# The expert stage of a hybrid RWKV-7 / DeltaNet / mixture-of-experts step in another blocking: 32-row blocks in one sequence, four products side by side

## The chip, the cores and the metric

The kernel runs on one core of a Trainium2 chip. A time is the device time of one execution in microseconds (us). Engines have the profile's names: PE (TensorE, matrix products; PEld its weight loads), DVE (VectorE), ACT (ScalarE), POOL (GpSimd), SP (SyncE, which here only issues DMAs). The core has 16 DMA engines, shared by all queues. Everything is float32; a trace shows each float32 product as two weight loads and two matmuls, a transpose as one of each.

## The reference, cut to what matters

One inference step over 640 tokens (128 context, 512 latent) of width 1024: modulated norm, token mixing (RWKV-7 heads and chunked Gated DeltaNet), output projection, and then a mixture of 32 experts, of which each token takes two. The change lies in this last part.

```
N_EXPERTS = 32 (4 groups of 8);  TOP_K = 2;  D_MODEL = 1024;  D_EXPERT = 512

grp_p = softmax(x @ router_group_w + b);  p_grp, grp = top_k(grp_p, 1)
in_grp = logits of the experts of that group; p_in, idx_in = top_k(softmax(in_grp), 2)
gate = p_grp * p_in / sum(p_in);  expert = grp * 8 + idx_in
... # the 1280 (token, expert) pairs are sorted by expert and padded to blocks
def expert_block(args):
    xi, e = args
    return (silu(xi @ wg[e]) * (xi @ wu[e])) @ wd[e]
out[token] += yb * gate           # then x + g2 * out, and a final RMSNorm
```

An expert has three matrices of 2 MB: gate and up (1024 x 512), down (512 x 1024). With the reference's inputs the router gives the 32 experts 41, 50, 93, 26, 38, 28, 47, 157, 69, 26, 55, 23, 18, 28, 47, 56, 20, 14, 3, 17, 26, 22, 29, 25, 16, 34, 38, 40, 53, 74, 31 and 36 rows. The size of the padded blocks is free: padding rows are never read back.

## The kernel before, in words

The program is written out engine by engine, with semaphores between the engines; the order of the work is the order of the code. The stages before the experts (projections, convolution, the two scans, output projection, routing) are not touched, except for the last vector instructions of the routing, which turn the counts into block numbers.

**Blocks and lanes.** The pairs of an expert are padded to blocks of `BT = 64` rows, so 37 blocks here. Even experts are lane 0, odd ones lane 1. Each engine runs a loop of 35 passes over `j`, in each pass one block of lane 0 and one of lane 1, each inside an `If(j < n_blocks[u])`. Lane 0 has 18 blocks, lane 1 has 19; the other passes only compare and jump.

**One block on PE** (L1068 to L1088). Gate and up products: the 64 token rows, transposed, are the stationary operand (128 x 64), the weights are moved through, 256 columns at a time; two products stand side by side in PE's columns (`ps[...][BT*h:BT*(h+1)]`, h = 0, 1), so the block's result lies in 128 partitions. Then PE transposes the rows of the lane's next block (L1052), the hidden vector h (L1081), and does the down product (L1088), again two side by side. ACT applies Silu to the gate product (L1652, a table load before each), copies the transposed rows (L1640) and, when DVE has copied the result to SBUF (L2227), stores it to `expert_rows` in HBM with two DMAs (L1658). DVE multiplies by the up product (L2220) and copies the transposed h (L2223). POOL gathers the rows of a later block by an indirect DMA (L1235, L1238).

**Weights.** Each lane has one home for gate, up and down. SP (L454 to L463) waits until the lane's previous block has finished with a matrix and then issues the next load into it; if the next block is of the same expert (`other` is 0), the DMA is issued with a false condition and moves nothing. SP walks through the blocks in order, so a load waits for every load listed before it.

**After the loop** POOL gathers the results of both experts of each token from `expert_rows` (L1264, ten indirect DMAs, in order of token tile), ACT scales the first (L1664), DVE adds the second and applies the gain, the residual and the final norm (L2235 to L2250), and SP stores the output (L468).

## Time and profile before

| | us |
|---|---|
| median of 3 runs | 1908.06 (1906.23 to 1910.07) |
| the profiled execution | 1907.05 |
| its span (first to last instruction) | 1905.2 |
| PE busy | 1526.3 (80%) |
| DVE busy | 674.6 (35%) |
| ACT busy | 579.7 (30%) |
| POOL busy | 223.5 (12%) |
| queue of SP's DMAs (q1) | 281.48 MB, 39.1% of the 16 engines' span |

The page divides the span into 40 slices of 47.6 us. The first 26 are the mixing and the routing; the expert loop is from slice 27 on, 1287 to 1857 us, and the last 48 us are the gathers, the final norm and the stores. The groups that this change touches are L1073 (gate and up products, 303.4 us busy), L1088 (down products, 135.2), L1052 (row transposes, 42.7), L1652 (37 table loads of 1283 ns and 37 Silus), L2220, L2223 and L2227. PEclk is the granted clock of TensorE as a share of 2.4 GHz; where it is 0.5 the clock is at its lower level, 1.2 GHz.

### The profile page before, as it was taken

Reading aid. Unit: us, or ns where it says so; the run is one execution under the profiler, and the core shown is the slowest. Engines: PE = TensorE matmul, PEld = TensorE weight load, DVE = VectorE, ACT = ScalarE, POOL = GpSimd, SP = SyncE. Lnnn points to the kernel's source line nnn. Section 1 sums busy time; section 2 is a strip of 40 time slices with the busy share of each in tenths; the row PEclk is TensorE's granted clock in tenths of the full one; section 3 lists DMA queues with packets and bytes.
Section 4 is the critical chain, followed back from the end, with each engine's and each line's share of the span. In section 5 each row is a group of like instructions: output and inputs, shape, how many; then the busy total and the mean of one; then the engine's idle time right before and its main releaser. Section 6 shows DMA issues by size and latency. Waiting matters only on the chain.

```text
span 1905.2 us, 35421 instructions
## 1 busy us (share of the span) xinstructions
PE 1526.3 (80%) x13964; PEld 1031.6 (54%) x13964; DVE 674.6 (35%) x1612; ACT 579.7 (30%) x1389; POOL 223.5 (12%) x389
## 2 busy tenths in 40 slices
PE   4999999969998589888985577629989888878880
PEld 2655566458877377777774333325545444444440
DVE  3000160136654577677775465220101000000005
ACT  3000124645554455555552121201111111111113
POOL 1000000021111422232220000021000000000001
PEclk9999998979999799999998778659999988899895
DMA  9433308600000000000002101428998999999964
GB/s 355 120 118 135 131 2 282 203 12 24 2 2 2 6 2 2 2 11 2 3 20 99 69 12 73 191 56 312 387 348 297 397 408 402 397 391 397 402 226 171
DMA packets 96490, 308.33 MB, mean 162 GB/s; under 512 B 25647, under 2 KB 47407, under 8 KB 79858
## 3 DMA queue, kind: packets, MB, share of 16 engines
q1 hardware_dynamic: 80950, 281.48, 39.1%
q0 software_dynamic: 4880, 15.48, 2.4%
q10 hardware_dynamic: 10544, 9.72, 1.6%
q8 instruction: 86, 1.41, 0.3%
q14 instruction: 30, 0.25, 0.0%
HBM read 303.49 MB, written 34.63 MB: 177 GB/s over the span
## 4 chain that ended last, share of the span: by engine, by line
PE 31%; DMA 19%; DVE 10%; issue 2%; ACT 2%; POOL 1%; ACTq 0%; DVEq 0%; SPq 0%; POOLq 0%
DMA fm<-in_expert_up 16%; PE ps L1073 9%; PE ps L1018 4%; PE ps L1088 3%; PE ps L609 3%; PE ps L618 2%; PE ps L824 2%; PE ps L862 1%; DVE ring L1808 1%; DMA x<-in_x_sample 1%; PE ps L1027 1%; PE ps L872 1%; DVE ring L1827 1%; PE ps L1052 1%; DVE x L1949 1%
## 5 line engine op out<-in xcount | busy, mean ns | idle before, releaser
L533 PE MATMUL ps<-hT,ring 128*128 128x320 f32 x704 | 197.5, 441 | 8.4 <-ACT hT L1285 5.5
L533 PEld LDWEIGHTS ps<-hT,ring 128*128 128x128 f32 x704 | 135.7, 194 | 75.5 <-issue 18.5
L1073 PE MATMUL ps<-fm,vz 128*64 128x256 f32 x1152 | 149.6, 421 | 31.9 <-DMA fm<-in_expert_up 28.2
L1073 PE MATMUL ps<-ring,vz 128*64 128x256 f32 x1216 | 153.8, 413 | 26.3 <-DMA ring<-in_expert_up 26.3
L1372 ACT COPY ring<-ps 64x256 f32<-64x256 f32 x300 | 109.9, 366 | 191.5 <-PE ps L609 187.8
L1073 PEld LDWEIGHTS ps<-ring,vz 128*64 128x64 f32 x1216 | 95.9, 149 | 89.2 <-DMA ring<-in_expert_up 31.8
L1073 PEld LDWEIGHTS ps<-fm,vz 128*64 128x64 f32 x1152 | 92.4, 152 | 93.5 <-DMA fm<-in_expert_up 33.2
L2220 DVE TENSOR_TENSOR vz<-vz,ps 128x256 f32<-128x256 f32 x37 | 15.6, 421 | 354.8 <-PE ps L1073 354.8
L1808 DVE COPY_PREDICATED ring<-tab,ps 128x256 f32<-128x256 int32 x150 | 66.8, 445 | 172.8 <-PE ps L618 172.8
L1652 ACT ACT_TABLE_LOAD x37 | 47.5, 1283 | 243.4 <-issue 243.4
L618 PE MATMUL ps<-ring 128*64 128x64 f32 x2400 | 105.4, 232 | 14.4 <-ACT ring L1372 14.4
L609 PE MATMUL ps<-ring 128*64 128x64 f32 x2400 | 104.5, 231 | 15.3 <-DVE ring L1808 5.9
L618 PEld LDWEIGHTS ps<-ring 128*64 128x64 f32 x2400 | 84.5, 141 | 42.7 <-ACT ring L1372 32.3
L1640 ACT COPY vz<-ps 128x512 f32<-128x512 f32 x39 | 22.8, 585 | 277.4 <-PE ps L1052 277.4
L609 PEld LDWEIGHTS ps<-ring 128*64 128x64 f32 x2400 | 84.8, 141 | 37.8 <-DVE ring L1808 10.5
L586 PE MATMUL ps<-ring,hT 128*128 128x512 f32 (+1 forms) x240 | 87.3, 520 | 0.8 <-PE ps L533 0.5
L1018 PE MATMUL ps<-ring,fm 128*128 128x512 f32 x160 | 79.2, 659 | 3.3 <-DVE scr L2161 3.3
L1088 PE MATMUL ps<-fm,modk 128*64 128x512 f32 x304 | 69.4, 598 | 13.8 <-DVE modk L2223 11.9
L2227 DVE COPY vz<-ps 128x512 f32<-128x512 f32 x37 | 25.6, 691 | 149.7 <-PE ps L1088 149.7
L1088 PE MATMUL ps<-hT,modk 128*64 128x512 f32 x288 | 65.8, 598 | 12.7 <-DVE modk L2223 12.7
L1052 PE MATMUL ps<-tab,vz 64*128 64x64 f32 x312 | 42.7, 279 | 33.0 <-DMA vz<-h_rows,gi 33.0
L586 PEld LDWEIGHTS ps<-ring,hT 128*128 128x128 f32 x240 | 45.8, 226 | 38.2 <-issue 36.9
(365 smaller groups left out, 2373.3 us busy)
## 6 DMA issues: line engine op xcount, KB each, us to landing
ring<-in_expert_gate SPq DMA_DIRECT2D x19, 2048.0 KB
ring<-in_expert_up SPq DMA_DIRECT2D x19, 2048.0 KB
fm<-in_expert_down SPq DMA_DIRECT2D x19, 2048.0 KB
fm<-in_expert_gate SPq DMA_DIRECT2D x18, 2048.0 KB
fm<-in_expert_up SPq DMA_DIRECT2D x18, 2048.0 KB
hT<-in_expert_down SPq DMA_DIRECT2D x18, 2048.0 KB
expert_rows<-scr SPq DMA_DIRECT2D x1, 18432.0 KB, 61.2
x<-in_ada_w SPq DMA_DIRECT2D x8, 2048.0 KB, 11.0
```

The source lines that it names most:

```text
L533: m = nc.tensor.matmul(ps[2 * (job % 2) + g][:, 0:HALF], ring[:, u, k, P * ct:P * (ct + 1)], hT[:, k, HALF * g:HALF * (g + 1)], start=k == ...
L586: m = nc.tensor.matmul(ps[4 + q % 4][:, 0:nc_], hT[:, k, P * t:P * (t + 1)], ring[:, u, k, 0:nc_], start=k == 0, stop=k == KD - 1)
L609: i = nc.tensor.matmul(ps[0][RD * h:RD * (h + 1), RD * s_:RD * (s_ + 1)], lower[par][:, s_, RD * h:RD * (h + 1)], r_x[par][:, s_, :], star ...
L618: i = nc.tensor.matmul(ps[1][RD * h:RD * (h + 1), RD * s_:RD * (s_ + 1)], r_xt[par][:, s_, :], r_y[:, s_, RD * h:RD * (h + 1)], start=True ...
L824: i = nc.tensor.matmul(ps[(2, 6)[d] + hh][:, 256 * half:256 * (half + 1)], r_bk[m % 2][rows, half, f, d, :], r_ar[m % 2][rows, f, d, :], s ...
L1018: m = nc.tensor.matmul(ps[3 + b][:, :], oT[:, k, :], wout[:, k, 512 * b:512 * (b + 1)], start=k == 0, stop=k == KD - 1)
L1052: m = nc.tensor.transpose(ps[u][:, BT * k:BT * (k + 1)], e_x[u][:, k, :], ident[0:BT, 0:BT])
L1073: m = nc.tensor.matmul(ps[2 + 2 * i + u][BT * h:BT * (h + 1), 0:256], e_xT[u][:, k, :], w_[:, k, 256 * h:256 * (h + 1)], start=k == 0, sto ...
L1088: m = nc.tensor.matmul(ps[6 + u][BT * h:BT * (h + 1), :], e_hT[u][:, n % 2, n // 2, :], wd[:, n, 512 * h:512 * (h + 1)], start=n == 0, sto ...
L1372: then(nc.scalar.copy(r_y[rows, :, rows], ps[0][rows, 0:256].rearrange("p (s n) -> p s n", n=RD)), f"y{k}_{it}")
L1652: nc.scalar.activation(e_h[u], ps[2 + u][:, 0:256], ACT.Silu).then_inc(*S.tick("silu"))
L1808: then(nc.vector.copy_predicated(four(r_x[par]), mask_half(k), ps[1][:, 0:256].rearrange("p (d s n) -> p d s n", d=2, s=2)), f"x{k}_{it}")
```

## The change

Blocks have 32 rows instead of 64. All blocks stand in one sequence, by expert, and the loop takes two of them a pass (`PAIRS` = 36 passes; 54 blocks here). A product of a block has a stationary operand of 128 x 32 and 128 moving columns (gate, up) or 256 (down), and four of them stand side by side in PE's columns. The two weight homes remain, now chosen by the expert's parity: PE reads the expert of a block from SBUF and jumps to one of two copies of the block's code; SP issues exactly one load per matrix and expert, when the last block of the expert two before has finished with that matrix (`ended`). The transposition of h is one instead of two. The result, in four groups of 32 partitions, is copied by four DVE instructions into 32 rows of 1024 and stored by one DMA of 4 KB a row. The down matrix is loaded in four runs of 4 KB per partition instead of two of 8 KB. The area of padded results that is zeroed early in the kernel shrinks from 4608 to 2432 rows.

```diff
-BT = 64
-LANES = 2
+BT = 32
+QT = P // BT
+HOMES = 2
+PAIRS = (NE + (2 * TOK - NE) // BT) // 2 + 1
+NB = 2 * PAIRS + 4
...
-            down_dram = A["expert_down"].rearrange("l e (h q c) n -> q (l e) h (c n)", h=2, c=2)
+            down_dram = A["expert_down"].rearrange("l e (h q) n -> q (l e) h n", h=QT)
...
-            with sp.Fori(1, NBL - 1) as j:
-                for u in range(LANES):
-                    M = s_moe[u]
-                    with sp.If(j < n_blocks[u]):
-                        e = sp.value_load(eb_i[0:1, bass.ds(j + u * NBL, 1)], min_val=0, max_val=LE - 1)
-                        other = sp.value_load(eb_i[0:1, bass.ds(j + (NB + u * NBL), 1)], min_val=0, max_val=1)
-                        for i in range(2):
-                            sp.wait_ge(*M.pe.at(("gate", "up")[i], j, 1))
-                            sp.dma_start(e_home[u][i], w_dram[i][:, bass.ds(e * LANES + u, 1), :].rearrange("p e n -> p (e n)"), cond=other).then_inc((ga_in, up_in)[i][u], 16)
-                        sp.wait_ge(*M.pe.at("down", j, 1))
-                        sp.dma_start(down_home[u], down_dram[:, bass.ds(e * LANES + u, 1)].rearrange("p e h n -> p (e h) n"), cond=other).then_inc(dn_in[u], 16)
+            with sp.Fori(1, NE // HOMES) as i:
+                for u in range(HOMES):
+                    ended = sp.value_load(pend_i[0:1, bass.ds(i * HOMES + (u - HOMES), 1)], min_val=1, max_val=2 * PAIRS - 1)
+                    for n in range(2):
+                        sp.wait_ge(*s_moe.pe.at(("gate", "up")[n], ended, 1))
+                        sp.dma_start(e_home[u][n], w_dram[n][:, bass.ds(i * HOMES + u, 1), :].rearrange("p e n -> p (e n)")).then_inc((ga_in, up_in)[n][u], 16)
+                    sp.wait_ge(*s_moe.pe.at("down", ended, 1))
+                    sp.dma_start(e_w[u][2], down_dram[:, bass.ds(i * HOMES + u, 1)].rearrange("p e h n -> p (e h) n")).then_inc(dn_in[u], 16)
...
+            def block_pe(i, b, p, u, loads):
+                S.begin(b)
+                wg, wu, wd = e_w[u]
+                pe.wait_ge(*M.act.at("xT", b, 1))
+                for n, w_ in enumerate((wg, wu)):
+                    pe.wait_ge((ga_in, up_in)[n][u], loads)
+                    for k in range(KD):
+                        for q in range(QT):
+                            m = nc.tensor.matmul(ps[2 + 2 * n + p][BT * q:BT * (q + 1), 0:P], e_xT[p][:, k, :], w_[:, k, P * q:P * (q + 1)], start=k == 0, stop=k == KD - 1)
+                    m.then_inc(*S.tick(("gate", "up")[n]))
...
+            with pe.Fori(0, PAIRS) as i:
+                for p in range(2):
+                    b = i * 2 + p
+                    expert = pe.value_load(eb_i[0:1, bass.ds(i * 2 + p, 1)], min_val=0, max_val=NE)
+                    home = pe.snap((expert & 1) + (expert >> 5) * 2)
+                    loads = pe.snap((expert >> 1) * 16 + 16)
+                    with pe.If(home < 1):
+                        block_pe(i, b, p, 0, loads)
+                    pe.end_ifs()
+                    other = pe.snap(((expert + 1) & 1) + (expert >> 5) * 2)
+                    with pe.If(other < 1):
+                        block_pe(i, b, p, 1, loads)
                     pe.end_ifs()
...
-                        act.wait_ge(*M.dve.at("y", j))
-                        for h in range(2):
-                            act.dma_start(yd[bass.ds((j + u * NBL) * BT, BT), 512 * h:512 * (h + 1)], e_y[u][BT * h:BT * (h + 1), :]).then_inc(y_out[u], 16)
+                        act.wait_ge(*M.dve.at("y", b))
+                        act.dma_start(yd[bass.ds(i * (2 * BT) + p * BT, BT), :], e_y[p]).then_inc(y_out[p], 16)
...
-                        nc.vector.tensor_copy(e_y[u], ps[6 + u][:, :]).then_inc(*S.tick("y"))
+                        for q in range(QT):
+                            nc.vector.tensor_copy(e_y[p][:, 2 * P * q:2 * P * (q + 1)], ps[6 + p][BT * q:BT * (q + 1), 0:2 * P]).then_inc(*S.tick("y"))
```

PE's order at the head of a block. `ps` is PSUM, `fm` and `ring` hold weights, `vz` holds the rows, `gi` the table of experts by block; ISA and REGISTER_ALU are register and semaphore instructions. Before, lane 0:

```order
L1065 COMPARE_AND_BRANCH
L1067 ISA
L1068 ISA [waits moe0_act]
L1070 ISA [waits moe0_dve]
L1073 MATMUL ps2<-fm,vz 64x256 [waits ga0_in]
L1073 MATMUL ps2<-fm,vz 64x256 x15
L1073 MATMUL ps4<-fm,vz 64x256 [waits up0_in]
L1073 MATMUL ps4<-fm,vz 64x256 x15
```

And in the changed kernel, the first of four copies of a block (its own line numbers):

```order
L1079 TENSOR_LOAD gi
L1079 ISA x2
L1082 REGISTER_ALU
L1082 ISA
L1082 COMPARE_AND_BRANCH
L1056 ISA
L1058 ISA [waits moe_act]
L1061 MATMUL ps2<-fm,vz 32x128 [waits ga0_in]
L1061 MATMUL ps2<-fm,vz 32x128 x31
L1061 MATMUL ps4<-fm,vz 32x128 [waits up0_in]
L1061 MATMUL ps4<-fm,vz 32x128 x31
```

A register load from SBUF now stands ahead of each block, and twice as many products, of half the rows and half the columns, make one block.

DVE's order in a block (`modk` and `vz` are SBUF tiles). Before:

```order
L2220 TENSOR_TENSOR vz<-vz,ps 128x256 [waits moe0_pe]
L2221 REGISTER_ALU
L2223 COPY modk<-ps 128x256 [waits moe0_pe]
L2224 REGISTER_ALU
L2225 ISA [waits moe0_pe]
L2227 COPY vz<-ps 128x512 [waits y0_out]
```

In the changed kernel:

```order
L2211 TENSOR_TENSOR vz<-vz,ps 128x128 [waits moe_pe]
L2212 REGISTER_ALU
L2214 COPY vz<-ps 128x128 [waits moe_pe]
L2215 REGISTER_ALU
L2216 ISA [waits moe_pe]
L2219 COPY vz<-ps 32x256 [waits y0_out]
L2219 COPY vz<-ps 32x256 x3
```

The first two instructions work on half the columns; the one copy of the result has become four.

ACT's order in a block, before:

```order
L1652 ACT_TABLE_LOAD
L1652 ACTIVATE vz<-ps 128x256 [waits moe0_pe]
L1653 REGISTER_ALU
L1640 COPY vz<-ps 128x512 [waits moe0_pe]
L1656 ISA
L1658 ISA [waits moe0_dve]
L1658 DMA expert_rows<-vz 64x512
L1658 ISA
L1658 DMA expert_rows<-vz 64x512
```

In the changed kernel:

```order
L1651 ACT_TABLE_LOAD
L1651 ACTIVATE vz<-ps 128x128 [waits moe_pe]
L1652 REGISTER_ALU
L1639 COPY vz<-ps 128x256 [waits moe_pe]
L1655 ISA
L1656 ISA [waits moe_dve]
L1656 DMA expert_rows<-vz 32x1024
```

The places are the same; one DMA is gone, and the Silu of the next block still stands behind the wait for DVE's copies of this one.

## Rows read from the trace of the kernel before

**Rows 1.** The page, DMA throughput in 40 slices of 47.6 us.

```profile
GB/s 355 120 118 135 131 2 282 203 12 24 2 2 2 6 2 2 2 11 2 3 20 99 69 12 73 191 56 312 387 348 297 397 408 402 397 391 397 402 226 171
```

**Rows 2.** The chain of waits at the loop's end: start us, us, what.

```profile
1786.79 28.94 DMA fm<-in_expert_up
...
1833.73 12.63 DMA ring<-in_expert_up
...
1853.81 3.67 PE ps L1088 x16
```

**Rows 3.** Busy time by stretch: engines (x instructions), PEclk, DMA share, GB/s.

```profile
1296.00:1424.00 128.00, 116.10 (x860) 67.46 (x858) 15.21 (x30) 20.84 (x28) 10.97 (x20) 1.00 0.99 381
1426.00:1440.00 14.00, 13.30 (x105) 8.03 (x102) 1.53 (x3) 3.90 (x5) 1.09 (x2) 1.00 0.18 48
1820.00:1832.00 12.00, 11.30 (x86) 6.62 (x84) 1.54 (x3) 2.25 (x3) 0.00 (x0) 1.00 0.23 43
```

**Rows 4.** DMA queues, 1287 to 1847 us: packets, MB, share of 16 engines.

```profile
q1 hardware_dynamic: 16638, 187.55, 85.2%
q0 software_dynamic: 2960, 9.70, 5.4%
q10 hardware_dynamic: 5665, 9.31, 4.7%
q8 instruction: 2, 0.03, 0.0%
```

**Rows 5.** SP's first weight load of the loop: start us, us, line, DMA.

```profile
1294.21 0.36 SPq L460 DMA_DIRECT2D fm<-in_expert_gate  x1
```

**Rows 6.** The timeline, the first products and a later block: start us, us, engine, line.

```profile
1287.28 10.06 PE L1073 MATMUL ps<-fm,vz 128*64 128x256 f32 x64 [1.41 <-ACT vz L1640]
...
1302.98 7.08 PE L1073 MATMUL ps<-ring,vz 128*64 128x256 f32 x64
...
1303.41 0.69 DVE L2227 COPY vz<-ps 128x512 f32<-128x512 f32 x1 [4.04 <-PE ps L1088]
1304.28 1.23 ACTq L1658 DMA_DIRECT2D expert_rows<-vz  x2
1305.69 1.28 ACT L1652 ACT_TABLE_LOAD   x1 [6.61 <-issue]
...
1309.99 1.09 PE L1052 MATMUL ps<-tab,vz 64*128 64x64 f32 x8
...
1311.02 0.51 PE L1081 MATMUL ps<-tab,vz 128*128 128x128 f32 x2
...
1312.22 3.65 PE L1088 MATMUL ps<-fm,modk 128*64 128x512 f32 x16 [0.70 <-DVE modk L2223]
```

**Rows 7.** Groups by line: operation, xcount, busy us, mean ns, idle before.

```profile
L2223 DVE COPY modk<-ps 128x256 f32<-128x256 f32 x37 | 15.7, 424 | 38.1 <-PE ps L1081 38.1
L1652 ACT ACTIVATE vz<-ps 128x256 f32<-128x256 f32 x37 | 14.2, 383 | 8.0 <-PE ps L1073 7.6
```

**Rows 8.** Line L492, a product with 32 stationary columns: ns min/median/max, first and last start.

```profile
L492 PE MATMUL ps<-x,scr x16: 592/592/617, 56.7 to 58.1; 128*32 128x512 f32 x16
```

**Rows 9.** A dense stretch of small products in the scans (columns as in rows 3).

```profile
685.00:687.00 2.00, 2.00 (x59) 1.85 (x57) 1.15 (x3) 0.23 (x2) 0.00 (x0) 1.00 0.00 0
```

**Rows 10.** The end: the timeline, start us, us, engine, line, operation.

```profile
1858.59 1.21 ACTq L1658 DMA_DIRECT2D expert_rows<-vz  x2
...
1862.39 0.96 POOL L1264 DMA_INDIRECT fm<-expert_rows,gi  x1 [25.45 <-DMA expert_rows<-vz]
...
1871.62 1.28 ACT L1664 ACT_TABLE_LOAD   x1 [18.23 <-issue]
```

**Rows 11.** DMA queues, 20 to 36 us, loads in runs of 2 KB.

```profile
q1 hardware_dynamic: 3064, 6.18, 104.8%
```

**Rows 12.** DMA queues, 1047 to 1057 us, loads in runs of 4 KB.

```profile
q1 hardware_dynamic: 967, 3.09, 78.4%
```

**Rows 13.** DMA issues of the loop: xcount, median us to landing.

```profile
vz<-h_rows,gi POOLq DMA_INDIRECT x37, 9.1
```

More of the change, by code:

```diff
@@ L1646, in _ @@
-            with act.Fori(0, NBL - 1) as j:
-                for u in range(LANES):
-                    M, S = s_moe[u], s_moe[u].act
-                    S.begin(j)
-                    with act.If(j < n_blocks[u]):
-                        act.wait_ge(*M.pe.at("gate", j))
-                        nc.scalar.activation(e_h[u], ps[2 + u][:, 0:256], ACT.Silu).then_inc(*S.tick("silu"))
-                        act.wait_ge(*M.pe.at("xT", j))
+            act.wait_ge(*s_route.dve.at("pend"))
+            n_blocks = act.value_load(pend_i[0:1, NE - 1:NE], min_val=1, max_val=2 * PAIRS - 1)
@@ new lines, in rows_act @@
+            def rows_act(p):
+                return nc.scalar.copy(e_xT[p], ps[p][:, 0:KD * BT].rearrange("p (k n) -> p k n", n=BT))
+            act.wait_ge(*s_first.pe.at("xT"))
+            rows_act(0).then_inc(*s_first.act.tick("xT"))
+            M, S = s_moe, s_moe.act
+            act.sem_inc(*S.open())
+            with act.Fori(0, PAIRS) as i:
+                for p in range(2):
+                    b = i * 2 + p
+                    with act.If(b < n_blocks):
+                        S.begin(b)
+                        act.wait_ge(*M.pe.at("gate", b))
+                        nc.scalar.activation(e_h[p], ps[2 + p][:, 0:P], ACT.Silu).then_inc(*S.tick("silu"))
+                        act.wait_ge(*M.pe.at("xT", b))
@@ L2209, in _ @@
[L2209 to L2218 removed]
+            then(nc.vector.tensor_copy(pend_i, pend), "pend")
@@ new lines, in _ @@
+            then(nc.vector.tensor_tensor(big_block, pend.unsqueeze(1).to_broadcast([P, NB, NE]), b3(tab[:, T_BIOTA:T_BIOTA + NB], NE), ALU.is_le))
+            then(nc.vector.tensor_reduce(ebf, big_block, AX.X, ALU.add))
+            then(nc.vector.tensor_copy(eb_i, ebf), "eb")
+            n_blocks = dve.value_load(pend_i[0:1, NE - 1:NE], min_val=1, max_val=2 * PAIRS - 1)
+            M, S = s_moe, s_moe.dve
+            dve.sem_inc(*S.open())
+            for p in range(2):
+                dve.sem_inc(y_out[p], 16)
```

207 lines of the change are left out of this document (79 added, 128 removed).

## The prediction

> **What bounds the kernel now.** I read the slices of the page first: up to slice 26 the DMAs are mostly idle and nothing there is touched; from slice 28 to 38 they move about 400 GB/s [rows 1]. The chain of waits agrees: late in the loop it holds a wait of 29 us for up weights, and expert 31's up weights, 12.6 us, are what the last block waits for [rows 2]. So the loop is bound by the weight stream, not by PE. The stretches show where it is not: from 1426 to 1440 and from 1820 to 1832 the DMA share is 0.18 and 0.23 [rows 3]. There both homes are held by experts with several blocks, PE works flat out and no load may start. That is 14 x 0.82 = 11.5 and 12 x 0.77 = 9.2 us of idle stream, 20.7 us. Experts 0 and 1 are in SBUF when the loop starts; the first load after that is issued at 1294.21 [rows 5] and flows from about 1296.
>
> The weights of expert 31 land at 1833.73 + 12.63 = 1846.4, and PE ends at 1853.81 + 3.67 = 1857.5 [rows 2]. The path to the end is then: first load at 1296, stream time, stream gaps, the last blocks, the tail. I price the change on each.
>
> **Blocks.** From the row counts: 37 blocks of 64, 54 of 32. Of 32 rows the experts have 2 2 3 1 2 1 2 5 3 1 2 1 1 1 2 2 1 1 1 1 1 1 1 1 1 2 2 2 2 3 1 2 blocks. The 32 experts are loaded once each, before (the 30 in the loop are 188.7 MB, SP's queue moved 187.55 [rows 4]) and after.
>
> **The time of a block, t.** It decides how large the gaps get. Before, when nothing is waited for: 7.0 us gate and up, 1.0 row transposes, 0.5 transposes of h, 0.7 waiting for the copy, 3.65 down less 0.2 of overlap, 12.7 in all [rows 6]. Two paths compete after.
>
> PE's own: gate and up is 64 products, 128 matmuls. Before, 64 matmuls take 7.0 us, 109 ns each, for 256 columns with two side by side; half the columns and four side by side give 27 ns, so 3.5 us. That four do run side by side is shown by L492: 16 matmuls of 592 ns each, with 32 stationary columns, start within 1.4 us of one another [rows 8]. What the rows do not show is 128 of them at 27 ns; the densest stretch of small ones has 59 in 2 us, 34 ns, with waits among them [rows 9]. So 3.5 to 4.4 us. Row transposes: still eight weight loads of 128 columns, about 1.0. One transpose of h 0.3, wait for its copy 0.6, down 32 matmuls of 53 ns and the last one's end, 1.85. Sum 7.2 to 8.2 us. The register load and the jumps per block I cost at nothing, since the sequencer can do them while the down product runs (1.85 us where it had 3.65); without that cover they add what rival A says.
>
> The way round through DVE and ACT, from one down product's end to the next: 0.26 to DVE, four copies of 256 columns at 424 ns [rows 7] = 1.70 (one of 0.69 before), 0.18 to ACT, one DMA issue 0.5 (two took 1.23), 0.18, table load 1.28 [rows 6], Silu of 128 columns 0.28 (383 ns for 256), then DVE's product, PE's transpose, DVE's copy with their hand-overs 0.15+0.29+0.12+0.3+0.16+0.29+0.12 = 1.43, down 1.85. Sum 7.7 us. Before it was far shorter than PE's path; now they are level. I take t = 7.65 (bounds 7.2 and 9.0). The gathers have two blocks, 15.3 us, less about 1.3 us on POOL; they land 9.1 us after their issue [rows 13], so they stay hidden.
>
> **The stream.** Gathers and stores move 54 x 32 = 1728 rows instead of 37 x 64 = 2368, 27% less. Their shares were 5.4% and 4.7% of 560 us [rows 4], 30.2 and 26.3 us; 27% of it is -15.3 us. Down weights come in runs of 4 KB instead of 8. Per unit of share, 4 KB runs moved 3.09/(0.784 x 10 us) = 394 GB/s [rows 12], the weights of the loop 187.55/(0.852 x 560) = 393 [rows 4], runs of 2 KB 6.18/(1.048 x 16) = 369 [rows 11]. So between 0 and 67 MB x (1/369 - 1/393) = +11 us; I take +4. Stream: -11.3 us.
>
> **The start.** The first transposes wait for one gather instead of two; the loop's products, which began at 1287.28 [rows 6], start about 3 us sooner (a second gather issue of 0.9 and a second set of transposes and copy of 2), near 1284.5. But the load of expert 2 must wait for the gate product of expert 0's second block: 1284.5 + 7.65 + 3 (the loop's first products took 10.06 us instead of 7.08 before too [rows 6]) + 1.8 = 1297, flowing at 1299. +3 us.
>
> **The gaps.** With 16 us of stream an expert and 0.5 us a block of rows: expert 7 (5 blocks) gets its last weights 10.6 us after its first; its first block ends at 12.6, the fifth's gate product at 12.6 + 3 x 7.65 + 1.8 = 37.3, and the load of expert 9 flows at 39. Until then the stream has 10.6 + 16 + 3 = 29.7 us of work: gap 9.3. Expert 8 (3 blocks) follows at 43.2; its third gate product is done at 60.3, the load of expert 10 flows at 62, expert 9's and rows are through at 57.7: gap 4.3. Expert 2 (3 blocks) gives about 2. Expert 29 (3) gives none, 23.8 us against 28.6 of work. Experts of two blocks need 2t = 15.3 us against 16 + 1 of stream: none. Sum 15.6 instead of 20.7, -5 us. Here the finer blocks help: expert 31's load no longer stands behind a block of lane 0 (its up weights were issued at 1833.73 [rows 2], after the stream had run dry).
>
> **The end of the loop.** Sum so far -11.3 + 3 - 5 = -13.3: the up weights of expert 31, which landed at 1846.4, land at 1833.1, down 5.3 later, first block done 1.85 after, second 7.65 + 0.5 for the clock: 1848.4, against 1857.5. -9.1 us, since expert 31 has two blocks now.
>
> **The tail.** Four copies +1.0, one store less -0.7. Then ACT: its last issue ends at 1858.59 + 1.21 = 1859.80, yet L1664's table load starts at 1871.62 and ends 1.28 later [rows 10], 13.1 us in all. In between stand the 35 - 19 = 16 empty passes of its loop, 11.8 us or 0.74 each. After, 36 passes less 27 leave 9, a little dearer, 7.5 us; with the table load 8.9. Then the first two gathers (the first was issued 2.6 us after ACT's last issue [rows 10], the second 1.3 later, and they take an estimated 5 to 6 to land, less than the loop's 9.1 since the queues are empty) are level with it, 9 to 10 us. So -3 to -4, net -2.9.
>
> **Costed at nothing.** The larger comparisons of the routing (some +0.5 us on DVE before the scatter) against a token table of half the length to read; the second table, of experts by block, is hidden by POOL's ten scatters; the shorter zeroing lies hundreds of us ahead of any reader. Without cover, 1 us at most either way.
>
> **Sum.** -9.1 - 2.9 = -12.0 on the profiled 1907.05: 1895. The median of the runs is 1.0 above that execution, so 1896.
>
> **Rivals.**
> A, slower: t is 9.0 and not 7.65. If matmuls come at 34 ns, PE's path is 8.2, and if the register load, three comparisons and jumps no longer hide behind the short down product, a pass of register work like ACT's 0.74 us comes on top: 9.0. Each us of t adds about 4 to expert 9's gap, 2 to the next, 6 to the time at which expert 2 lets go, and 1 for the last block, 13 in all. The point from which it decides is t = 8.6; at 9.0 it is +17.5, and the experts with two blocks reach the stream's pace: 1913. For it: nothing in the trace has 128 small matmuls in a row. Against: in the old block the pieces of [rows 6] add up to the 12.7 us from one block to the next, so the jump cost nothing.
>
> B, slower: PE's instructions. Its loop was 2 x 180 matmuls and weight loads, now 4 x 338 = 1352; each block jumps over a copy of 340. In the old loop only two packets moved on the instruction queue in 560 us [rows 4], so it stayed resident. If the new one doesn't, each block waits for a fetch, and the shortest way through a DMA in the rows, from the end of a store's issue to the gather that waits for it, is 2.6 us [rows 10]: t about 10.2, so 2.55 x 13 = 33 us of gaps and last block, and some 3 us more for several of the twelve experts of two blocks (20.4 against 17), +50: 1946. Decides from 1 us a fetch. The Trainium skill (Runtime: NRT & Kernel Launch, Instruction fetch mechanics) speaks for it: a taken branch to a target outside the two-page window forces a fetch before execution goes on; by that rule alone the sum is this rival's. The same section gives PE room for 2048 instructions, by which the sum stays as it is. The trace agrees with the latter as far as it goes, two packets in 37 blocks.
>
> C, hardly any gain: the 4 KB runs cost as 2 KB ones (+7 over my +4) and the gaps do not shrink: 1904 to 1907. For it: the stream's throughput isn't steady, 381 GB/s from 1296 to 1424 [rows 3] and 391 to 408 later [rows 1].
>
> D: the change doesn't do what it says, only two products run side by side. Gate and up stay 7 us, t = 11.2, PE bound: 1960 and more. Against: rows 8.
>
> **How the numbers follow.** 0.2% of this kernel, 3.8 us, is what can be told from no change. Forecast 0.55, own range 1886 to 1903. C 0.12 (0.03 still faster, 0.09 same). A 0.18 (0.03 same, 0.15 slower). B 0.12 and D 0.03, slower. So faster 0.58, same 0.12, slower 0.30. The range 1884 to 1926 leaves out B, D and a little on either side.
>
> **What would show it.** Right: gate and up of a block in 3.5 to 4.4 us and blocks of expert 7 about 7.7 us apart; ACT's table load about 2.4 us after each down product; 54 Silus; q0 and q10 moving 7.1 and 6.8 MB; DMA share near 1 from 1299 on, with idle stretches of about 9 and 4 us after expert 8's load; 9 empty passes before ACT's last group. Wrong: q8 packets throughout the loop (B); PE idle between down and gate with weights landed (A); a stream longer than 522 us for the same bytes (C).

## The result

The changed kernel takes 1902.72 us (median of 20 runs, 1894.52 to 1908.38), the kernel before 1908.04 (20 runs on the same chips, 1902.17 to 1913.38). The ratio is 0.9969, 95% interval 0.9959 to 0.9979: 5.9 us faster, surely faster, by less than half of what was forecast. The profiled execution took 1901.8 us with a span of 1899.9, which is 5.3 us less than the span before (1905.2). All differences below are between these two profiled executions, unless a ratio is given.

The page of the changed kernel, cut to what is compared with [rows 1]; the slices are 47.5 us:

```profile
span 1899.9 us, 47999 instructions
...
GB/s 354 113 116 132 147 2 266 33 12 24 2 2 2 6 2 2 2 11 3 2 21 66 102 12 35 203 72 182 342 406 245 359 409 401 408 408 402 397 319 171
```

The loop is bound by the stream of weights as before: 400 GB/s in most slices from 28 on. The hole of slice 30 (counted from 0) is there too, and deeper: 245 GB/s, where it was 297. A hole is a stretch in which the stream of weights stands still, because no load may start.

The stretches at the holes (columns as in [rows 3], with which they compare):

```profile
1320.80:1326.70 5.90, 5.12 (x149) 4.13 (x153) 1.81 (x5) 1.01 (x1) 0.88 (x1) 1.00 0.25 61
1344.80:1351.20 6.40, 5.08 (x148) 4.10 (x152) 1.72 (x5) 1.34 (x2) 0.87 (x1) 1.00 0.20 49
...
1436.60:1452.60 16.00, 13.31 (x331) 10.63 (x330) 4.50 (x12) 3.42 (x6) 2.11 (x4) 1.00 0.13 34
1472.00:1477.20 5.20, 3.97 (x132) 3.42 (x128) 1.67 (x4) 1.39 (x2) 0.29 (x1) 1.00 0.23 60
```

Length times the idle share, as the forecast counted it, gives 4.4 + 5.1 + 13.9 + 4.0 = 27.4 us of idle stream in four holes (before experts 3, 4, 9 and 10), where there were 20.7 in two.

DMA queues, 1287 to 1847 us, the window and the columns of [rows 4]:

```profile
q1 hardware_dynamic: 24480, 188.75, 85.0%
q0 software_dynamic: 2592, 7.08, 4.0%
q10 hardware_dynamic: 2496, 6.82, 3.4%
q8 instruction: 6, 0.10, 0.1%
```

Gathers and stores took 7.4% of 560 us where they took 10.1%, -15.1 us, and more weights went through in a slightly smaller share. Six packets of code moved, where two did.

The chain of waits over the loop's first blocks (start us, us, what; "issue" is time in which TensorE's own instructions other than products run):

```profile
1284.41 1.10 PE ps L1044 x8
...
1285.92 2.00 issue
1287.92 5.12 PE ps L1061 x128
...
1298.63 0.75 issue
...
1306.10 6.96 issue
1313.06 6.18 PE ps L1061 x128
...
1323.51 3.70 PE ps L1061 x128
...
1328.96 1.93 PE ps L1073 x32
1330.89 0.44 issue
1331.33 3.70 PE ps L1061 x128
...
1336.95 1.93 PE ps L1073 x32
```

The steady block is at the bottom: gate and up 3.70 us for 128 matmuls, 29 ns each, so four strips do run side by side; down 1.93. From down to down it takes 7.99 us (1328.96 to 1336.95). Three things were not in the forecast: 2.00 us of TensorE's control ahead of the first product, a stop of 6.96 us ahead of the third block, and 0.44 us of control between blocks. After every second block, where the loop's end and two more comparisons are passed, it is longer, as TensorE's timeline shows (start us, us; in brackets the idle time before):

```profile
1348.05 3.70 PE L1061 MATMUL ps<-fm,vz 128*32 128x128 f32 x128 [1.22 <-issue]
```

And the chain at the end, to compare with [rows 2] and [rows 10]:

```profile
1828.46 15.19 DMA fm<-in_expert_down
...
1843.78 3.62 PE ps L1073 x32
1847.40 3.49 PE ps L1061 x128
...
1853.20 2.85 PE ps L1073 x32
...
1862.30 5.29 DMA fm<-expert_rows,gi
...
1867.61 1.16 ACT fm L1662
```

The last weights land near 1843.6, and TensorE ends at 1856.05, where it ended at 1857.5: only some 1.4 us of the 9.1 that were forecast. After it ACT's first product of the final part starts at 1867.61, 11.6 us behind TensorE's end instead of 15.4 (1871.62 + 1.28 = 1872.90 against 1857.5), and it waits for the gather, not for empty passes.

### The profile page after: what moved, and what is told of

The parts are those of the page before. It is cut to its first block, busy times and chain, and to the rows that moved or that the text cites. A ratio compares the mean times of both kernels' runs of the same rounds, so it can differ in the third digit from the quotient of the medians.

```text
span 1899.9 us, 47999 instructions
## 1 busy us (share of the span) xinstructions
PE 1464.2 (77%) x19752; PEld 1085.1 (57%) x19753; DVE 742.3 (39%) x1820; ACT 600.1 (32%) x1439; POOL 242.7 (13%) x425
## 4 chain that ended last, share of the span: by engine, by line
PE 32%; DMA 15%; DVE 10%; issue 4%; ACT 2%; POOL 1%; DVEq 0%; SPq 0%; POOLq 0%; ACTq 0%
PE ps L1061 8%; DMA ring<-in_expert_up 7%; PE ps L1012 4%; PE ps L1073 4%; DMA fm<-in_expert_up 4%; PE ps L603 3%; PE ps L612 2%; PE ps L818 2%; PE ps L1044 2%; DMA hT<-in_expert_down 2%; PE ps L856 1%; DMA x<-in_x_sample 1%; DVE ring L1806 1%; PE ps L1021 1%; PE ps L866 1%
## 5 line engine op out<-in xcount | busy, mean ns | idle before, releaser
L1651 ACT ACT_TABLE_LOAD x54 | 69.3, 1283 | 293.4 <-DVE vz L2219 293.3
L1061 PE MATMUL ps<-fm,vz 128*32 128x128 f32 x3456 | 121.2, 305 | 52.4 <-DMA fm<-in_expert_gate 19.1
L1061 PE MATMUL ps<-ring,vz 128*32 128x128 f32 x3456 | 116.2, 298 | 57.2 <-issue 28.0
L2219 DVE COPY vz<-ps 32x256 f32<-32x256 f32 x216 | 90.3, 418 | 149.2 <-PE ps L1073 144.2
L1061 PEld LDWEIGHTS ps<-fm,vz 128*32 128x32 f32 x3456 | 108.3, 123 | 70.4 <-issue 23.7
L1061 PEld LDWEIGHTS ps<-ring,vz 128*32 128x32 f32 x3456 | 105.4, 121 | 74.3 <-issue 37.8
L603 PE MATMUL ps<-ring 128*64 128x64 f32 x2400 | 104.4, 231 | 15.5 <-DVE ring L1806 5.9
L1044 PE MATMUL ps<-tab,vz 32*128 32x32 f32 x440 | 58.7, 275 | 32.7 <-DMA vz<-h_rows,gi 32.7
L1044 PEld LDWEIGHTS ps<-tab,vz 32*128 32x128 f32 x440 | 52.5, 197 | 45.2 <-DMA vz<-h_rows,gi 32.9
L1639 ACT COPY vz<-ps 128x256 f32<-128x256 f32 x55 | 20.5, 372 | 181.8 <-PE ps L1044 181.8
L1073 PE MATMUL ps<-fm,vz 128*32 128x256 f32 x864 | 60.4, 427 | 17.1 <-DVE vz L2214 10.5
L1073 PE MATMUL ps<-hT,vz 128*32 128x256 f32 x864 | 59.8, 423 | 15.9 <-DVE vz L2214 10.4
```

The source lines that it names most:

```text
L603: i = nc.tensor.matmul(ps[0][RD * h:RD * (h + 1), RD * s_:RD * (s_ + 1)], lower[par][:, s_, RD * h:RD * (h + 1)], r_x[par][:, s_, :], star ...
L1044: m = nc.tensor.transpose(ps[p][:, BT * k:BT * (k + 1)], e_x[p][:, k, :], ident[0:BT, 0:BT])
L1061: m = nc.tensor.matmul(ps[2 + 2 * n + p][BT * q:BT * (q + 1), 0:P], e_xT[p][:, k, :], w_[:, k, P * q:P * (q + 1)], start=k == 0, stop=k == ...
L1073: m = nc.tensor.matmul(ps[6 + p][BT * q:BT * (q + 1), 0:2 * P], e_hT[p][:, n, :], wd[:, n, 2 * P * q:2 * P * (q + 1)], start=n == 0, stop= ...
L1651: nc.scalar.activation(e_h[p], ps[2 + p][:, 0:P], ACT.Silu).then_inc(*S.tick("silu"))
L2219: nc.vector.tensor_copy(e_y[p][:, 2 * P * q:2 * P * (q + 1)], ps[6 + p][BT * q:BT * (q + 1), 0:2 * P]).then_inc(*S.tick("y"))
```

## The experiments

All ratios are to the kernel before, timed beside it; the changed kernel's is 0.9969. A distance to the changed kernel is the difference of the ratios times 1908 us. By the intervals such a distance is known to 2 to 4 us.

### Two loops of equal length hold a block

Theory 1 said that two loops hold a block at the same length, so that neither alone can be shortened with profit. **early_load** moves TensorE's look-up:

```
 rows_pe(1 - p, 0, KD).then_inc(*S.tick("xT"))
...
+look_up(1 - p, i * 2 + (p + 1))   # value_load of the next expert, home, other, loads into registers
 pe.wait_ge(*M.dve.at("h", b))
...
-expert = pe.value_load(eb_i[0:1, bass.ds(i * 2 + p, 1)], min_val=0, max_val=NE)
-home = pe.snap((expert & 1) + (expert >> 5) * 2)
+home = pe.snap(turn[p][0], min_val=0, max_val=3)
```

> The changed kernel, with TensorE's look-up of the next block (its load of the expert's number from SBUF and the three register values made from it) moved from behind the down product to the wait for h in the middle of the block before, where TensorE has nothing to do. Theory 1 (the missing 7 us are block time and the first pass): in the changed kernel a block is held by two loops of about equal length, TensorE with its control between blocks (7.8 to 8.65 us) and ACT with DVE (7.96 us from one down product to the next). This run shortens only the first of them, by the 0.9 us of load and arithmetic: block time from about 8.1 to 7.96 us, 13 us per us of block time as forecast, and 1 us or more at the loop's start, where that control stood on the path: 1 to 4 us faster than the changed kernel (about 1900). Theory 2 (TensorE's control alone is what holds a block): blocks of 7.4 us and 9 us or more gained, about 1893. Rival (block time is covered by the stream of weights wherever it matters): no change beyond 1 us.

Measured: 1903.71 us, 0.9967 [0.9953, 0.9981], level with the changed kernel (0.4 us faster by the ratios), where 1 to 4 us were expected. The timeline (start us, us, engine, line) shows the second loop bare, from one down product's start to the next:

```profile
1325.08 1.93 PE L1086 MATMUL ps<-fm,vz 128*32 128x256 f32 x32 [0.49 <-DVE vz L2226]
...
1327.29 1.76 DVE L2231 COPY vz<-ps 32x256 f32<-32x256 f32 x4 [2.26 <-PE ps L1086]
1329.23 0.32 ACTq L1668 DMA_DIRECT2D expert_rows<-vz  x1
1330.02 1.28 ACT L1663 ACT_TABLE_LOAD   x1 [5.77 <-DVE vz L2231]
...
1331.31 0.28 ACT L1663 ACTIVATE vz<-ps 128x128 f32<-128x128 f32 x1
...
1331.83 0.29 DVE L2223 TENSOR_TENSOR vz<-vz,ps 128x128 f32<-128x128 f32 x1 [2.78 <-ACT vz L1663]
...
1332.71 0.29 DVE L2226 COPY vz<-ps 128x128 f32<-128x128 f32 x1 [0.60 <-PE ps L1081]
...
1333.06 3.36 PE L1086 MATMUL ps<-hT,vz 128*32 128x256 f32 x32 [0.49 <-DVE vz L2226]
```

It takes 7.98 us: the down product, four copies, the store's issue, the table load that stands behind it in ACT's order, Silu, and the way back. The last row shows something else: this down product takes 3.36 us and not 1.93. I come back to it.

**late_store** breaks that second loop and leaves the first:

```
                         rows_act(1 - p).then_inc(*S.tick("xT"))
-                        act.wait_ge(*M.dve.at("y", b))
-                        act.dma_start(yd[bass.ds(i * (2 * BT) + p * BT, BT), :], e_y[p]).then_inc(y_out[p], 16)
                     act.end_ifs()
+                    with act.If(b < n_blocks + 1):
+                        act.wait_ge(*M.dve.at("y", b, 1))
+                        act.dma_start(yd[bass.ds(i * (2 * BT) + p * BT, BT), :], e_y[1 - p]).then_inc(y_out[1 - p], 16)
+                    act.end_ifs()
...                 # the places of the rows are shifted by one block to match
```

> The changed kernel, with the store of a block's result issued by ACT only after Silu and the copy of rows of the block after it, so that the table load ahead of Silu and Silu itself no longer stand behind DVE's four copies of y. (The slots are shifted by one block, so that block 0 stores a spare row block.) Theory 1: the loop over ACT and DVE falls from 7.96 to below 7.4 us, but TensorE's control between blocks still stands and gives 7.8 to 8.65: block time hardly moves, 0 to 2 us faster than the changed kernel. Theory 2 (the loop over ACT and DVE alone holds a block): 5 us or more faster. Rival (block time is covered by the stream): no change.

Measured: 1904.93 us, 0.9974 [0.9963, 0.9984]: no gain, 1 us above the changed kernel and within the noise of it. Its blocks, where nothing else is waited for, still come 8.0 to 8.8 us apart.

**both** joins the two edits.

> Both edits at once: the early look-up and the late store. Theory 1: neither loop is left, a block falls to what the chain gate, up, h, transpose, copy, down needs on TensorE, about 7.4 us; 0.7 us less at 13 us of time per us of block, and 1 us at the start: 8 to 10 us faster than the changed kernel, about 1893, which is more than the sum of the two single edits. If one of the two loops alone holds the block, this run equals the single edit that breaks that loop. Rival (covered by the stream): within 1 us of the changed kernel.

Measured: 1893.40 us, 0.9910 [0.9891, 0.9929]: 11 us faster than the changed kernel, where the single edits gave nothing. This fits two loops of the same length, of which both must be broken before a block gets shorter. For the late store the case is clean; the early look-up changed one thing more, the granted clock, to which I come below. With both edits TensorE's timeline has no pause between down and gate, and blocks 7.52 us apart where the clock is at its upper level:

```profile
1351.73 1.93 PE L1086 MATMUL ps<-hT,vz 128*32 128x256 f32 x32 [0.49 <-DVE vz L2227]
1353.48 3.68 PE L1071 MATMUL ps<-ring,vz 128*32 128x128 f32 x128
...
1359.25 1.93 PE L1086 MATMUL ps<-fm,vz 128*32 128x256 f32 x32 [0.49 <-DVE vz L2227]
```

The rival, block time covered by the stream, falls. 11 us, less 1 to 2 us at the start, for some 0.6 to 0.8 us of block time make 11 to 17 us per us; the forecast's 13 lies within this.

### The stop in the first pass

**warm_pass** runs TensorE's loop once with every block left out, in the time in which TensorE waits for the first rows:

```
+pe.reg_mov(passes, 1)
+pe.reg_mov(skip, 2)
+with pe.Fori(0, 2) as lap:
+    with pe.Fori(0, pe.snap(passes, min_val=1, max_val=PAIRS)) as i:
...                 # the four bodies as before; home and other are raised by skip, so no body runs in lap 0
+    with pe.If(lap < 1):
...                 # first rows, as before
+        pe.reg_mov(passes, PAIRS)
+        pe.reg_mov(skip, 0)
```

> The changed kernel, with one pass of TensorE's loop run ahead with every block left out, in the 30 us in which TensorE waits for the first rows: it only jumps past the four bodies. Theory 1: the stop of 5.36 us at a jump in the first pass is the one-time loading of code; with the jumps made once before, it is gone, expert 2's loads leave some 3 us and expert 3's some 5 to 7 us earlier, and since the stream's later pauses are set by TensorE's progress the whole end moves with it: 5 to 7 us faster than the changed kernel, about 1897. The six packets of code on the queue that carried them stand before the first rows. Rival (the stop is hidden, because the pause before expert 9 comes out of rows per expert and is merely filled later): the pause before expert 9 grows by what the first one loses and the time moves by under 1 us.

Measured: 1894.35 us, 0.9922 [0.9905, 0.9940]: 9 us faster than the changed kernel, more than expected. In the trace four jumps of 2.8 to 5.6 us stand between 1264 and 1283 us, in idle time, and five of the six packets of code with them (the sixth at 1284.56, still ahead of the first row transposes at 1286.85). The chain of the first blocks, to compare with the 6.96 above:

```profile
1297.71 1.93 PE ps L1069 x32
1299.65 0.61 issue
...
1305.72 1.93 PE ps L1069 x32
1307.65 1.61 issue
1309.26 3.70 PE ps L1057 x128
```

Between down products 2 and 3 the changed kernel takes 16.8 us (1304.17 to 1320.99) and this one 9.0 (1305.72 to 1314.71). So the stop cost 7.8 us once: 5.4 at the jump itself and, behind it, a gate product of 6.18 us instead of 3.70. Between the first and the second down product it takes 8.0 us instead of 9.4, since the pause of 0.75 us in the gate product is gone too. Together that is 9.2 us, about what the run gained. The rival said that the later hole before expert 9 would swallow it. It did not grow (15.5 us without a packet of weights against 16.1).

Of the first two holes only the one before expert 3 is gone. The one before expert 4 stays, 5.5 us without a packet of weights (1339.4 to 1344.8) against 6.5 (1344.7 to 1351.2); in all_three below, with shorter blocks as well, it is gone too.

**all_three** has early look-up, late store and the jump-only pass.

> The changed kernel with the early look-up, the late store and the jump-only pass together. Theory 1: what the run with the first two gained (10 us: blocks of 7.5 us instead of about 8.1) and what the run with the third gained (9 us: the 7.8 us stop of the first pass) are different stretches of TensorE's time and add up, since both move the same progress that sets when the weights of experts 3, 9 and 10 can be loaded: 16 to 19 us faster than the changed kernel, 1885 to 1888, pauses of the weight stream of about 15 us in all. Rival (both fill the same pauses of the stream): no faster than the better of the two, about 1893.

Measured: 1889.93 us, 0.9896 [0.9878, 0.9913]: 14 us faster than the changed kernel, short of the 16 to 19 expected; the interval overlaps that of both (11 us), so the timing alone does not prove a sum. The traces do. In the profiled executions the last weights land, counted from the first row transposes, 558.8 us later in the changed kernel, 550.8 in both, 548.7 in warm_pass and 542.9 here. Alone the edits bring the landing forward by 8.0 and 10.1 us, together by 15.8, of a sum of 18.1. Two of the four holes are gone. Of the rest these are the first hole and what stands before it:

```profile
1296.00:1425.00 129.00, 108.35 (x2526) 88.44 (x2518) 33.49 (x89) 28.02 (x44) 15.27 (x29) 0.92 0.97 371
1425.20:1438.50 13.30, 11.88 (x318) 9.90 (x322) 4.21 (x11) 3.82 (x6) 2.11 (x4) 1.00 0.16 39
```

### Is the slope 13?

**slow_ring** makes DVE's four copies twice, the first time into unused space:

```
                         for q in range(QT):
+                            nc.vector.tensor_copy(modf[0:BT, 2 * P * q:2 * P * (q + 1)], ps[6 + p][BT * q:BT * (q + 1), 0:2 * P]).then_inc(*S.tick("y"))
+                        for q in range(QT):
```

> The changed kernel, with DVE's four copies of a block's result made twice (once into unused space, then as before), which adds 1.76 us to the loop over ACT and DVE and nothing to TensorE's. Theory 1: that loop was 7.96 us, so blocks go to 9.7 us where weights are there, 1.6 us above the changed kernel's 8.1; at the forecast's 13 us of time per us of block time that is 21 us: 1924 plus or minus 4. Rival (the forecast's slope was too large, since most blocks wait for weights): under 10 us slower, which would also say that block time can't have cost the missing 7 us.

Measured: 1969.23 us, 1.0303 [1.0284, 1.0322]: 64 us slower than the changed kernel, three times the expectation. The direction holds, the size fails. The chain late in the loop shows the first reason:

```profile
1856.32 2.92 PE ps L1073 x32
...
1867.07 3.41 PE ps L1073 x32
...
1878.06 3.42 PE ps L1073 x32
```

The blocks take 10.8 to 11.4 us (the next down products start at 1889.43 and 1900.67), where the added copies alone explain 9.54, the shortest step found. The down product takes 3.4 us for 1.93: the granted clock was 0.82 from 1290 to 1480 us, where the changed kernel has 0.94. The five blocks of expert 7 take 55.1 us between two loads, 11.0 each, where they took 41.7, 8.3 each: not 1.6 us a block were added, but 2.7.

The second reason is that holes grow where there were none. The weights' packets pause at the four old holes for 7.5, 12.5, 34.2 and 14.9 us, where they paused for 6.0, 6.5, 16.1 and 5.3. That is 35 us more for 2.7 us a block, 13 per us, the forecast's slope. Two new pauses, 4.4 and 13.4 us, stand before experts 30 and 31, behind experts 25 to 28 with two blocks and 29 with three; at 11 us a block two blocks need 22 us, against some 17 us of stream an expert. The forecast's rival A had said that this begins at a block of 9.0; the expectation here used the slope of the old holes alone. Some 8 us more stand between the last landing and TensorE's end, 20.4 us where there were 12.9.

### The clock, and the size of the code

Why did early_load gain nothing at all, where its start alone was 1 us earlier? In it about every second down product ran slow. This is a stretch with one of them:

```profile
1333.40:1336.80 3.40, 3.40 (x44) 1.94 (x40) 0.13 (x1) 0.00 (x0) 0.30 (x1) 0.50 0.97 399
```

The granted clock is 0.50, that is 1.2 instead of 2.4 GHz, after TensorE had waited 0.76 us for h and 0.49 for hT in the block. Two kernels were to fill these waits with 20 or 8, and 12, small products:

```
+def keep_busy(p, n):
+    for r in range(n):
+        q = r % QT
+        nc.tensor.matmul(ps[5 - p][BT * q:BT * (q + 1), 256:256 + P], ident[:, 0:BT], ident, start=True, stop=True)
...                 # called ahead of the waits for h and hT
```

> The kernel with the early look-up alone, plus 32 small matmuls a block that compute nothing that is used (the identity times the identity into a free part of PSUM), 20 in TensorE's wait for h and 12 in its wait for hT, some 0.9 us of work in waits of 0.8 and 0.5 us. In the run with the early look-up alone the loop over ACT and DVE took 7.98 us a block, but about every second down product ran at the granted clock of a half (3.36 us instead of 1.93), blocks of 9.2 us, 37.5 us at half clock up to 1480 us against 20.5 in the changed kernel. Theory 1 (the gain of the early look-up was eaten by the lower clock that TensorE is granted when its waits lie together in one place): with the waits filled, blocks are 7.98 us in a row, the half-clock stretches up to 1480 us shrink to below 20 us and this run is 2 to 5 us faster than the early look-up alone. Rival (the lower clock is not tied to these waits): half-clock stretches as before, no gain or a loss of up to 2 us from filler that overruns a wait.

> The kernel with early look-up, late store and jump-only pass together, plus 8 and 12 such matmuls in the two waits of a block. There blocks of 7.5 us already came in a row where weights were there, with little wait left to fill; the half-clock stretches fell where TensorE waits for weights, which the filler does not cover. Theory 1: no change beyond 2 us against the three edits without filler (ratio to the kernel before about 0.990). Rival (any filler raises the clock): the half-clock time of 1490 to 1750 us falls and the run is 3 us or more faster.

Measured: 2577.36 us, 1.3503 [1.3472, 1.3534], and 2547.65 us, 1.3338 [1.3299, 1.3378]. Neither theory had this. The chain of early_filled:

```profile
1509.26 7.89 issue
...
1527.99 13.84 issue
```

and its instruction queue from 1287 to 1847 us, where the changed kernel moved 6 packets:

```profile
q8 instruction: 127, 2.08, 1.8%
```

This is rival B of the forecast, made real: the code no longer stays. A block of the changed kernel is some 360 records on TensorE and its queue, 338 of them matmuls and weight loads; the filler adds 128 of these in early_filled and 80 in all_filled. Counted by records, the loop with its four bodies has some 1400 instructions in the changed kernel, 1920 and 1730 in these two. Somewhere between 1400 and 1730 the loop ceases to stay, and then the jumps around a block cost 8 to 14 us in the chain above. Of this the Trainium skill (Runtime: NRT & Kernel Launch, Instruction fetch mechanics) says that a taken branch beyond a window of two pages forces a fetch, and that TensorE has room for 2048 instructions. Neither holds here as it stands: bodies of 338 matmuls and weight loads were jumped over for 500 us without a packet, and a loop of some 1730, by its records, did not stay.

So the clock's question was put again with few instructions, one unused product of 512 columns and one of 256:

```
+def keep_busy(p, n):
+    nc.tensor.matmul(ps[5 - p][:, 0:n], ident, tab[:, 0:n], start=True, stop=True)
```

> The two kernels with filler took 2577 and 2548 us: their loops on TensorE, some 1900 and 1730 instructions long by their records, were loaded again in every pass, jumps of 3 to 7.5 us all along, so they say nothing on the clock. This is the same question with few instructions: the early look-up alone, plus one product of the identity with 512 columns of a table in TensorE's wait for h and one with 256 columns in its wait for hT; what they compute is not used. That is 16 to 32 instructions in the loop. The code should stay where it is after the first pass (90 packets of code as in the changed kernel). Theory 1 (the early look-up's gain was eaten by half-clock stretches, since TensorE's waits lie together): blocks of 7.98 us in a row instead of every second one at 9.2, half-clock time up to 1480 us from 37.5 to below 20 us, 2 to 5 us faster than the early look-up alone (ratio to the kernel before 0.994 to 0.996). Rival (the clock is not tied to these waits): as the early look-up alone, 0.997.

> Early look-up, late store and jump-only pass together, with one unused product of 256 columns in TensorE's wait for hT. Theory 1: blocks there already follow at 7.5 us where weights are there, and the clock falls where TensorE waits for weights, which this doesn't fill: within 2 us of the three edits alone (ratio 0.990). Rival (any filler helps the clock): 3 us or more faster.

Measured: early_busy 1902.07 us, 0.9958 [0.9943, 0.9972]; all_busy 1886.15 us, 0.9866 [0.9849, 0.9884]. The stretch from 1290 to 1480 us of early_load, then of early_busy (two kernels, columns as in [rows 3]):

```profile
1290.00:1480.00 190.00, 157.82 (x3470) 126.22 (x3466) 45.61 (x122) 39.02 (x61) 22.15 (x42) 0.90 0.79 302
```

```profile
1290.00:1480.00 190.00, 173.43 (x3522) 131.73 (x3525) 45.35 (x122) 39.02 (x61) 22.14 (x42) 0.96 0.80 303
```

The clock goes from 0.90 to 0.96, the blocks of 9.2 us are gone, and the half-clock time in this stretch falls from 37 to 17 us, as theory 1 had it. But the filler overran the waits, so blocks came 8.2 to 8.4 us apart and not 7.98, and the gain, 1.7 us, is within what the runs can tell. The clock's part is shown in the records; that it ate the gain of early_load is only likely.

all_busy is 6 us faster than all_three, which its theory did not expect and the trace does not explain: holes and landings agree within 1 us. The two were timed beside different sets of runs of the kernel before, their intervals touch, and the two profiled executions stand the other way round (spans of 1887.5 and 1883.3 us), so I leave it open. It is the fastest kernel of this study, 25 us faster than the kernel before and 20 us faster than the changed one.

### Two terms of the forecast by themselves

**before_20** cuts the kernel before to 20 passes (`Fori(0, NBL - 1)` becomes `Fori(0, 20)` on four engines).

> The kernel before, with the block loops of TensorE, POOL, ACT and DVE cut from 35 to 20 passes, of which the inputs fill 19 at most: it leaves out empty passes alone. The forecast gave 2.9 us of its gain to the shorter tail (fewer empty passes in front of the final gathers). If that is right this run is 2 to 4 us faster than the kernel before. If the gathers' own chain sets the tail, it is level with it.

Measured: 1906.02 us, 0.9974 [0.9960, 0.9989], 5 us faster (2 to 8). The timeline at the end (compare [rows 10], where the table load stood at 1871.62):

```profile
1863.37 1.28 ACT L1664 ACT_TABLE_LOAD   x1 [7.35 <-issue]
...
1871.72 1.15 ACT L1664 ACTIVATE fm<-fm,scr 128x1024 f32<-128x1024 f32 x1 [7.07 <-DMA fm<-expert_rows,gi]
```

TensorE ends at 1860.1 here, so ACT starts 11.6 us behind it: the same as in the changed kernel, and 3.8 less than before. The tail's term was right, a little small. It also says that most of what the change gained, 5 of 6 us by the medians of these ratios, could have been had by shorter loops alone.

**long_runs** loads down weights in 16 KB runs:

```
-down_dram = A["expert_down"].rearrange("l e (h q) n -> q (l e) h n", h=QT)
+down_dram = A["expert_down"].rearrange("l e (q h) n -> q (l e) h n", h=QT)
...
-w_[:, k, P * q:P * (q + 1)]
+w_[:, k, :].rearrange("p (c q) -> p q c", q=QT)[:, q]
```

> The changed kernel, with each partition holding four neighbouring rows of a down matrix, so that down weights are loaded in runs of 16 KB instead of 4 KB; to match, the gate and up products of strip q read every fourth column (a stride of 16 bytes in the moving operand). In the changed kernel 62.9 MB of down weights in 4 KB packets took 160.3 us of 16 engines, where at the price of the 16 KB packets (125.8 MB in 314.9 us) they would take 157.5. Theory 1: 2 to 4 us off the stream, 2 to 4 us faster than the changed kernel if the strided read costs nothing; the gate product then still takes 3.70 us of 128 matmuls. If the stride costs, these 3.70 us grow, and at 13 us per us of block time half a microsecond of it already eats the gain. Rival (the stream's rate is that of HBM and not of packets): packets get shorter and the sum of bytes per us stays; no change.

Measured: 2018.96 us, 1.0572 [1.0549, 1.0594], 115 us slower. TensorE's timeline:

```profile
1380.38 7.55 PE L1061 MATMUL ps<-ring,vz 128*32 128x128 f32 x128 [1.18 <-issue]
```

A moving operand with a stride of 16 bytes doubles the time of the product: 7.55 us for 3.70, 59 ns a matmul. The Trainium skill (SBUF — State Buffer, the section on the DMA port swizzle) says that SBUF has lines of 16 bytes, that full bandwidth needs at least two hits per line, and that each access that crosses to a new line pays a penalty; the trace agrees, with 59 ns where the contiguous read takes 29. Blocks of 11.9 us bound the kernel, so the run says nothing on the stream and leaves the forecast's term for the runs of 4 KB to the packets' times below.

## Why the prediction was wrong

Right in direction, wrong in size: 1896 was forecast, 1902.7 measured, inside the range; -12.0 us of span, of which -5.3 came. Two costs that the sum put at nothing failed: TensorE's register load and jumps in every block, and the one-time loading of the longer code. Step by step, by its own terms:

**The block, t.** Missed: 7.65 forecast, 7.95 to 8.6 measured at the upper clock, and the failed step is "the register load and the jumps per block I cost at nothing". The down product of 1.93 us does not cover them; 0.44 to 1.26 us stand out. Gate and up were right (3.70 in 3.5 to 4.4). The way over DVE and ACT was put at 7.7 and is 7.98; "now they are level" was right, and late_store without gain shows how level (so does early_load, but for the clock that changed with it). Rival A named the register work as a cause and put t at 9.0. Its other half, matmuls of 34 ns, did not come (29). The truth lies between the forecast and A.

**The gaps.** Missed: -5 forecast, +6.7 measured by the same count (27.4 against 20.7). The hole before expert 9 is 13.9 and not 9.3: its working has three blocks of t in it, of which 8.3 instead of 7.65 explains some 2 us; the rest I can't assign. The two before experts 3 and 4 are 9.5 us instead of 2. The first of them comes from the stop in the first pass, which no term of the sum held: in warm_pass it is gone. The second hardly shrinks there and is gone only in all_three, which points to block time. Rival B priced a fetch per block, and the text asked only whether the code stays. It stays, but it must be loaded once, and that is 7.8 us on the path at the third block and 1.4 at the second, as warm_pass shows.

**The start.** Missed: +3 forecast; SP's load of expert 2 is issued at 1300.84 instead of 1294.21 [rows 5], +6.6. The forecast had the loop's first product near 1284.5; at 1284.41 the row transposes start, and the product only at 1287.92, since their own time, the copy and the 2.00 us of control ahead of the first product had been left out. Part of it is chance: before, the transposes started at 1282.78, and in the edited kernels, whose work up to there is the changed kernel's but for a few instructions, they start between 1280.5 and 1291.8.

**The stream.** Better than forecast, by luck. The last packet of weights ends 8.2 us earlier (1843.2 instead of 1851.4), so with +6.6 of start and +6.7 of holes the stream itself took 21.5 us less, where 11.3 were forecast. The rows term, -15.3, was right to the tenth or two (-15.1). The other was not: +4 for the runs of 4 KB, about -4 measured. The 4 KB packets cost 3.2 us more than the 8 KB ones had (160.3 against 157.1 us of 16 engines), near the forecast, but the 16 KB packets took 6.8 us less than before (314.9 against 321.7), and no run says why. Some 3 us of the 21.5 stay unassigned. Rival C had its price wrong, for the runs of 4 KB cost 3 and not 11 us; that the gaps would not shrink came true.

**The end.** Missed by 2.9: 10.0 us from the last landing to TensorE's end forecast, 12.9 measured. After the last wait, 15.19 us, the two down products took 3.62 and 2.85 us for 1.93, at granted clocks of 0.51 and 0.65; 0.5 us had been allowed for the clock.

**The tail.** Right, a little small: -2.9 forecast, -3.9 measured here and -3.8 in before_20.

Sum, forecast and measured: start +3 and +6.6, gaps -5 and +6.7, stream -11.3 and -21.5, which gives the last landing, -13.3 and -8.2. From it to TensorE's end +4.2 and +6.8 (12.9 against 6.1 before); the tail -2.9 and -3.9; in all -12.0 and -5.3. The start and the gaps lost 15.3 us against the forecast, and the stream gave back 10.2 of them for a reason that the forecast did not have: without this luck the changed kernel would have been the slower one. D is refuted by the 29 ns.

## What to carry to other kernels

When work is cut into smaller pieces, price what each piece pays on the sequencer: register loads, comparisons and jumps were hidden behind a product of 3.65 us here and stood out behind one of 1.93. Look for every loop of waits that runs through a block; where two are level, a single edit shows nothing, and only both together show the gain. And unrolling by buffer parity multiplies the code: here its first pass had to be loaded, which cost 9 us on the path until the jumps were made in idle time before, and with the filler every pass paid.

## What the hardware showed that was not expected

- A jump of TensorE took 2.8 to 7.6 us while packets of code were moving; in the same loop, without them, 0.2 us where it was taken and 0.1 where it was not.
- A loop of some 1400 instructions on TensorE stayed after its first pass (6 packets of code), loops of some 1730 and 1920 were loaded anew all along (132 and 127 packets in 560 us), and the time went up by a third.
- Reading every fourth 4-byte element as the moving operand took 59 ns for a product of 128 columns with four strips side by side, where the contiguous read took 29.
- In early_load, with waits of 0.8 and 0.5 us in a block of 8 us, the granted clock stood at a half in about every second down product (3.36 us for 1.93), 37 us in all from 1290 to 1480 us; with unused products in these waits it was 17 us. There a waiting TensorE was paid twice, once for the wait and once for the slower product behind it.
